# Another order in memory for the rows of a pair of weight chunks

## The diff under test

Row p of a pair goes to another place in memory. On the host the 128 rows are taken as 16 groups of 8 and transposed: the row of partition 8e + i lies at place 16i + e. The load reads the pair with that pattern, so each partition receives what it received before. `EIGHTH` is 8. The destination, the size of a load, the padding, the semaphores and everything behind the load stay as they were; the single chunks at the end are not changed.

```diff
+EIGHTH = P // 16
...
             def load_pair(c):
                 slot = slot_of("w", c)
                 slot_free(LOADS.index(("w", c + 1)))
-                sp.dma_start(raw[:, slot:slot + 2].rearrange("p s n -> p (s n)"), weight_pairs[c // 2][:, 0:2 * SUBS * N]).then_inc(
+                rows_of = weight_pairs[c // 2].rearrange("(i e) n -> e i n", i=EIGHTH)
+                sp.dma_start(raw[:, slot:slot + 2].rearrange("p s n -> p (s n)"), rows_of[:, :, 0:2 * SUBS * N]).then_inc(
                     raw_landed[slot // 2], 16)
...
-        "weight_pairs": np.pad(weights[:PAIRED].reshape(-1, 2, P, SUBS * N).transpose(0, 2, 1, 3).reshape(-1, P, 2 * SUBS * N),
+        "weight_pairs": np.pad(weights[:PAIRED].reshape(-1, 2, 16, EIGHTH, SUBS * N).transpose(0, 3, 2, 1, 4).reshape(-1, P, 2 * SUBS * N),
                                ((0, 0), (0, 0), (0, PAD))),
```

## The computation

```python
xn = rmsnorm(h, g_pre_mix)
proj = xn @ w_in                                   # q, k, v of two attentions, two gates
...
ya = neighbourhood_attention(qa, ka, va, rpb) @ w_branch_a
yb = gqa_attention(qb, kb, vb) @ w_branch_b
mix = (jax.nn.sigmoid(gate_a) * ya + jax.nn.sigmoid(gate_b) * yb) @ w_out
h = h + rmsnorm(mix, g_post_mix)
gu = rmsnorm(h, g_pre_ffn) @ w_ffn_in
g, u = jnp.split(gu, 2, axis=-1)
h = h + rmsnorm((jax.nn.silu(g) * u) @ w_ffn_out, g_post_ffn)
e = p_l @ w_ple
h = h + rmsnorm(jax.nn.sigmoid(h @ w_ple_gate) * e, g_ple)
```

## The kernel as it stood

| what | before |
|---|---|
| median of 2 runs | 802.75 us (798.74 to 806.76) |
| the profiled execution | 801.82 us |
| its span on the slowest core (core 5) | 800.0 us (all cores 792.7 to 800.0) |
| TensorE matmul busy, core 5 | 631.5 us, 79% |
| VectorE, ScalarE, GpSimd busy, core 5 | 115.0, 91.6, 26.1 us |
| moved by DMA, core 5 | 266.05 MB, mean 333 GB/s |
| loads of pairs | 123 of 2 MB |

### Profiler output for the unedited kernel

How to read it: one execution, slowest core, us unless ns; L and a number is a source line. 1 busy time by engine, 2 the same in 40 slices (tenths; PEclk the granted TensorE clock), 3 DMA queues, 4 the chain that set the end, 5 groups by cost and what they waited for, 6 DMA issues and landing times.

```text
span 800.0 us, 5503 instructions; the slowest of 8 cores (792.7 to 800.0 us)
## 1 busy us (share of the span) xinstructions
PE 631.5 (79%) x2366; PEld 212.5 (27%) x2366; DVE 115.0 (14%) x180; ACT 91.6 (11%) x175; POOL 26.1 (3%) x27
## 2 busy tenths in 40 slices
PE   0998999999996679698777876777677696756865
PEld 0433444343332222222222222222122121211223
DVE  2045100300103210310101101101100000000314
ACT  3001001002121110210101001101000000000212
POOL 5221000000000000000000000000000000000000
PEclk9999888888889987777778789989999879999987
DMA  8999999998999999999999999999999999999992
GB/s 267 316 340 342 337 346 341 343 342 297 342 339 342 341 346 345 338 350 340 346 346 342 348 342 347 342 338 346 343 348 343 342 344 340 345 343 348 337 338 82
DMA packets 19888, 266.05 MB, mean 333 GB/s; under 512 B 2380, under 2 KB 2892, under 8 KB 3480
## 3 DMA queue, kind: packets, MB, share of 16 engines
q1 hardware_dynamic: 19784, 265.44, 97.1%
q10 hardware_dynamic: 80, 0.26, 0.1%
HBM read 265.17 MB, written 0.52 MB: 332 GB/s over the span
## 4 chain that ended last, share of the span: by engine, by line
DMA 54%; PE 35%; issue 7%; DVE 2%; ACT 1%; SPq 0%; DVEq 0%; POOL 0%; POOLq 0%
DMA raw<-weight_pairs 54%; PE bank L904 20%; PE bank L899 12%; PE bank L1027 1%; PE bank L937 1%; DVE h L794 0%; ACT shift L471 0%; PE bank L995 0%; PE bank L982 0%; PE bank L1002 0%; PE bank L956 0%; DVE out_t L858 0%; DVE qb L701 0%; DVE qb_ss L681 0%; DVE qb_r L693 0%
## 5 line engine op out<-in xcount | busy, mean ns | idle before, releaser
L904 PE MATMUL bank<-raw,h_s 128*64 128x512 f32 (+1 forms) x928 | 230.8, 652 | 71.7 <-DMA raw<-weight_pairs 70.4
L904 PEld LDWEIGHTS bank<-raw,h_s 128*64 128x64 f32 x928 | 69.5, 156 | 223.7 <-issue 117.8
L904 PE MATMUL bank<-raw,hid_s 128*64 128x512 f32 x352 | 91.3, 670 | 36.4 <-DMA raw<-weight_pairs 36.3
L899 PE MATMUL bank<-raw,win_s 128*128 128x512 f32 x160 | 86.8, 691 | 18.8 <-DMA raw<-weight_pairs 18.8
L904 PE MATMUL bank<-raw,own_s 128*64 128x512 f32 x384 | 97.8, 674 | 0.0
L471 ACT COPY shift<-bank 64x512 f32<-64x512 f32 (+1 forms) x61 | 34.1, 560 | 528.8 <-PE bank L904 527.7
L904 PEld LDWEIGHTS bank<-raw,hid_s 128*64 128x64 f32 x352 | 26.0, 151 | 100.7 <-DMA raw<-weight_pairs 52.2
L899 PEld LDWEIGHTS bank<-raw,win_s 128*128 128x128 f32 x160 | 34.2, 218 | 63.5 <-issue 63.3
L904 PEld LDWEIGHTS bank<-raw,own_s 128*64 128x64 f32 x384 | 29.8, 152 | 65.0 <-issue 64.5
L904 PE MATMUL bank<-raw,mix_s 128*64 128x512 f32 x128 | 37.1, 738 | 8.4 <-DMA raw<-weight_pairs 7.8
L904 PE MATMUL bank<-raw,att_s 128*64 128x512 f32 x128 | 31.4, 627 | 13.3 <-DMA raw<-weight_pairs 13.3
(11 more groups left out here) (144 smaller groups left out, 234.9 us busy)
## 6 DMA issues: line engine op xcount, KB each, us to landing
raw<-weight_pairs SPq DMA_DIRECT2D x123, 2048.0 KB, 31.5
raw<-weight_singles SPq DMA_DIRECT2D x3, 1024.0 KB, 32.8
raw<-x_win SPq DMA_DIRECT2D x1, 1024.0 KB, 6.6
raw<-x_rest SPq DMA_DIRECT2D x1, 1024.0 KB, 10.1
raw<-weight_singles SPq DMA_DIRECT2D x2, 512.0 KB, 29.7
rope_kt<-rope_k SPq DMA_DIRECT2D x1, 256.0 KB
bias<-rpb_rows SPq DMA_DIRECT2D x1, 256.0 KB
y<-out_t SPq DMA_DIRECT2D x1, 256.0 KB, 2.9
```

The lines of the kernel that those rows point to most:

```text
L899: ins = nc.tensor.matmul(bank[:, acc_bank(a + n)], tile[:, k], moving, start=k == 0, stop=k == UNITS[u][1] - 1)
L904: ins = nc.tensor.matmul(bank[half, acc_bank(a), 0:width], stationary[NAMES[u]][:, k], moving, start=k < 2, stop=ends)
```

## Measured

Change in run time: +49.5%.

The kernel became much slower: 1,197.37 us (median of 11 runs, 1,169.45 to 1,214.68) against 805.96 us for the kernel before (10 runs, 798.16 to 809.34). The two medians give a ratio of 1.486; the ratio on record, taken over the executions in the chip's faster state as far as there are any, is 1.495, with a 95% interval of 1.485 to 1.504. The profiled execution took 1,212.68 us. In it the loads are slower on all eight cores: their mean rates are 220 to 249 GB/s, against 333 to 336 GB/s before.

The account below looks back on a forecast made before the run. The prediction took weight loads to bound the kernel from about 200 to 760 us. It summed no terms: no change, 801 us, range 786 to 816, with side cases of 10.4 us less (792 us) or 30 us more (832 us).

Parts of the forecast that it names:

- It alters only which addresses the sixteen engines read at the same moment.: In the paired weight loads: bytes, loads, packets and waits stay; only runs read together change, one row apart instead of eight.
- The waits, which were to stay too: TensorE's waits for pairs of chunks, 130.0 us in 68 pieces, were to be left as they are.
- The engines are not held in step by anything.: In the weight loads: a load takes 31.5 us to land, several in flight, so DMA engines run free of each other.
- The memory gives nearly the same rate for either order.: In the weight loads: rows one or eight apart read about equally fast; within 2%, chance 0.72.
- The kernel is bound by the loads of the weights: From about 200 to 760 us: weight loads set the time, DMA engines busy 0.98 to 1.00, 343 or 344 GB/s.
- the cores said to have other amounts of TensorE work: Cores 0, 2 and 5 after 200 us: differing TensorE work but the same rate, taken as a ceiling behind the engines.
- The strongest way to a slower end: Weight loads: near runs meet in one memory part, 5% less rate, 30 us more, 832 us; chance of over 2% slower 0.15.

## Review

### Why the prediction was wrong

The prediction was 801 us, within 786 to 816, and no change; the kernel took 1,197.37 us.

- **The main cause.** The change doesn't only alter which rows of memory are read. With the read pattern written as 16 groups of 8 rows, the 16 DMA engines write into other partitions of SBUF at the same moment, and they get in each other's way there. The rate of the slowest core falls from about 343 to about 220 GB/s, and 266.05 MB at 220 GB/s are 1,209 us. The number that shows it: with eight plain loads of 16 rows for each pair, the same addresses and the same packets took 1,180.77 us when the sixteen rows went into partitions eight apart, and 1,597.71 us when they went into sixteen neighbouring partitions. The kernel before, which loads the same 128 rows from the same layout with a single load, took 801.31 us beside them. What eight times as many loads cost by themselves was not measured apart, so the step from these loads to the change rests on their equal rate and run times and on the beat below.

- **How the engines collide.** A run of 16 KB (one partition's share of a load, one packet) takes 611 ns at its usual shortest in the kernel before and 1,192 ns (median of the slowest core) after the change, about twice as long. That fits two engines that share one way into SBUF. At 220 GB/s eight ways in would each carry 27.5 GB/s, about what one engine reaches in its 611 ns runs (16,384 B / 611 ns = 26.8 GB/s). The Trainium skill ("SBUF — State Buffer", section "Door 1: The DMA port swizzle") maps the 128 partitions to 16 DMA ports: partitions go to ports in fours, and p and p + 32 share one. By it, engines that each start at a multiple of eight partitions meet on eight of the sixteen ports, two at each; one that runs ahead of its partner by less than four runs meets it in only some of every four. The trace agrees in the rate (220 GB/s, or 8 x 27.5), in the doubled time of a run and in times that come back every four runs, told in the next point. "DMA: Bandwidth & Descriptors", section "The descriptor swizzle", of the Trainium skill says that a plain load of 128 partitions is dealt out so that each engine keeps to one port; the 611 ns runs of the kernel before agree. By these two sections the sixteen runs that the kernel before reads at one moment lay four rows (66,560 bytes) apart within each half of the partitions, and not eight, as the prediction and the experiments took it; no run read them at that distance under the new dealing.

- **The beat in the trace.** On one engine a run starts as the last one ends (within 30 ns), so the packet records of a core can be strung into sequences. After the change the run times in them repeat every four runs (1235, 1181, 779, 1007, then 1232, 1171, 767, 996 ns on one core): a run and the fourth behind it correlate at 0.93 to 0.98 on the eight cores. In the kernel before it is -0.05 to -0.01. The plain loads into partitions eight apart have the same beat (0.96 to 0.97). So the change behaves in this as those loads do.

- **The step that failed: "It alters only which addresses the sixteen engines read at the same moment."** Bytes and packets did stay (19,888 packets, 266.05 MB), but how a load's rows are dealt to the engines, and so which partitions are written together, did not. The prediction took the destination as unchanged, as its text in the diff is, and put no cost on it; it cost 391 us of median time. The waits, which were to stay too, grew from 130.0 to 392.8 us (TensorE for the pairs, slowest core).

- **"The engines are not held in step by anything."** The prediction took this from the 31.5 us that a load needs to land, with several in flight, and so expected no cost from runs that meet. Wrong as well, in what it was used for. After the change nearly all the runs of the slowest core take 1,105 to 1,279 ns (5 to 95%), against 611 to 1,214 before, and the slow rate holds for the whole span there; the same four times that come back run after run say that the engines keep their places to each other. On another core the rate rose from 214 to 344 GB/s as the run went on, and a quarter of its runs took under 896 ns. There the beat changes with the rate: at about 750 us two of every four runs on one engine took 648 to 761 ns, the others 1,151 to 1,199 ns. That fits collisions that fade, slowly, as the engines drift apart; what drives the drift, and why it differs from core to core, was not found out.

- **"The memory gives nearly the same rate for either order."** Nothing that was run contradicts this. Runs read 16,640, 18,432, 133,120 and 147,712 bytes apart, always as 16 groups of 8 rows, took 1,185 to 1,208 us. So the expectation wasn't put to the test: whether neighbouring rows would help or harm where the writes don't collide was not tried, and the lower rate of the writes hides it here.

- **"The kernel is bound by the loads of the weights"** held, and is why the lost rate shows in full in the time. Two readings of it were too wide: the DMA engines are not busy to the end (0.62 on core 5 from 760 us on), and the cores said to have other amounts of TensorE work have nearly the same in the same stretch (558 and 554 matmuls).

- **The strongest way to a slower end** was named as sixteen near runs that meet in the same part of the memory, at 5% of the rate, 832 us. The place was wrong and the size too small by far: with the sixteen runs put eight rows apart (133,120 bytes), the distance that the prediction takes for the old one, still read as 16 groups of 8, the kernel took 1,208.46 us.

- **A rival that fell:** that a pattern of three steps is slow in itself. With each of the 128 rows cut into two halves with a gap, which is also three steps, the kernel took 810.28 us at about 340 GB/s, against 801.31 us beside it.

- **What stays open.** The traces name no engine and no partition for a packet, so that each engine gets eight neighbouring partitions in the changed load is concluded, from the plain loads into partitions eight apart, which have the same rate (mean 227 GB/s), run times (median 1,169 ns) and beat. Sixteen neighbouring partitions have that beat too (0.81 to 0.95), so the beat alone doesn't say which partitions share a way. No run gave sixteen plain rows to partitions that don't share ways. And sixteen neighbouring partitions gave about 155 GB/s in the first half of the run on the slowest core, not the 110 that four engines at one way in would give: their first runs took up to 2,301 ns, near four times 611, but soon after it was 1,736 ns (median), and why it settled there was not found out.

### What to carry to other kernels

Where a kernel lives on the rate of its loads, the shape of the read pattern is part of the destination: as far as these runs show, its slowest step (the outermost dimension) decides which rows go to which engine, and so which partitions are written at the same moment. Keep the slowest step at the 128 partitions (here 810.28 us even with a third step inside the rows) rather than at 16 (1,185 to 1,208 us for four different layouts). Before giving a reason in the memory to a slow load, look at how long the runs take: a narrow spread at twice the usual shortest time, with the DMA engines fully busy, and times that come back every few runs on one engine, speak for engines that share a way.

### What the runs showed that was not expected

- Cores with the same program came apart: 1,068.1 to 1,210.9 us in the profiled execution after, against 792.7 to 800.0 us before. Near its end core 1 was back at the rate of before, while core 0 was still slow:

```profile
core 0: us, PE busy (x) PEld busy (x) DVE busy (x) ACT busy (x) POOL busy (x), PEclk, DMA share, GB/s
...
1000.00:1040.00 40.00, 21.45 (x76) 5.73 (x72) 1.36 (x2) 1.31 (x3) 0.00 (x0) 0.89 1.00 245
...
core 1: us, PE busy (x) PEld busy (x) DVE busy (x) ACT busy (x) POOL busy (x), PEclk, DMA share, GB/s
...
1000.00:1040.00 40.00, 29.17 (x134) 8.99 (x128) 10.87 (x17) 9.89 (x20) 0.54 (x1) 1.00 1.01 336
```

- Loads cut into 8 KB runs (35,632 packets in place of 19,888) kept 329 GB/s of mean rate against 333, and took 810.28 us against 801.31 us beside them: at this size the number of runs counts for little.
- The DMA share is no measure of the rate: it was 1.00 or 1.01 at 157, 220 and 343 GB/s alike.
